# A transformer layer on eight cores: transposes moved from TensorE to DMA, and the third block's first norm moved in time and between engines

## The chip, the cores and the metric

The kernel runs on all 8 cores of one Trainium2 chip. Every core runs the same program on its own tokens and reads its own copy of the weights from HBM. The metric is the device time of one execution in microseconds (us), which is that of the slowest core. A core has five engines that run their own instruction streams and meet only at semaphores: PE (TensorE, matrix products), DVE (VectorE), ACT (ScalarE), POOL (GpSimd) and SP (SyncE, which here only starts transfers).

## What is computed

One layer for two request groups. Each core takes 1,536 tokens: 1,024 of one "sample" sequence and two "prompt" sequences of 256. The reference, cut to what matters:

```python
h = rmsnorm(x, n1) * (1 + scale1) + shift1            # six modulation vectors from silu(cond) @ w_ada
xf, q, k, v = split(h @ w_in, [256, 1024, 1792])      # D = 1024; 6 heads of 2 x 64; v 6 x 128
q, k = rmsnorm per 64 columns; sample tokens get an axial rotary embedding
k_all, v_all = concat(k, cached 512 keys) for the sample   # prompts: their own 256 keys
a = softmax(q1 @ k1.T / 8) - lam * softmax(q2 @ k2.T / 8)  # per head, then o = a @ v
o = rmsnorm(o, subg) * (1 - lam_init)                 # per token and head, over 128 columns
x = x + gate1 * (concat(fourier_mix(xf), o) @ w_out)
h2 = rmsnorm(x, n2) * (1 + scale2) + shift2
x = x + gate2 * ((silu(conv3(h2 @ w_gate)) * (h2 @ w_up)) @ w_down)   # D_FF = 2816
```

The outputs are y, and the keys and values of the prompts.

## The kernel before

Activations lie transposed: 128 of the 1,024 features on the partitions, tokens along the free dimension, in three blocks of 512 tokens (0 and 1 are the sample, 2 the prompts). Every engine's stream is written out by hand, with semaphore waits; nothing is scheduled by a compiler. So the order in the code is the order on the engine, and a wait holds up all that stands behind it on that engine.

**Projection.** 42 units, each 8 matmuls of 128x512 for one chunk of 128 output columns and one block (line 515). Their order is the list `order`, an entry being (chunk, block). Chunks 0 and 1 are the Fourier input, 2 to 7 the queries, 8 to 13 the keys. Step t of a common loop holds, on each engine, the work of unit t, t-1 or t-3: the square on ACT (L928), the mean of squares on PE (L524), its logarithm and exponential on ACT (L935, L937), the normalising multiply on DVE (L1165), and for sample units a cast and a multiply by the cosine on POOL (L1426, L1431), a product with a permutation on PE (L531) and two DVE operations (L1176, L1179). A unit may overwrite a PSUM bank only when the multiply L1165 of the unit four before it is done.

The input norm of blocks 2 and 0 is done before the loop. That of the third block, block 1, is done inside it by tables: `sq1_at`, `rstd1_at` and `xn1_at` say at which step the squares, the reciprocal root (ACT, L887, L889) and the scaling of two of the eight feature chunks (DVE, L1119) stand; `h_dve`, `h_act` and `h_pool` say which engine applies the modulation to which chunk (DVE L1129, POOL L1413). Unit 16 is the first that reads block 1. `T_V` gives the steps of the value products (L613, L615), `T_UH` and `T_U` those of the Fourier mixing (L540, L555).

**Attention.** 156 steps. Step t computes the scores of 128 keys against 512 queries for both halves of a head (PE L710, L711, two of four PSUM banks in turn), ACT takes the exponential of 128x1024 (L1023), and two steps later PE adds the weighted values, 8 matmuls of 128x129 (L731), with tokens on the output partitions. 18 groups (head by 512 queries) finish one after the other; `end_step[g]` is the step of a group's last weighted values. DVE then copies the sums out of banks 4 to 6 (`evict`, L1226 to L1230), combines the halves (`combine`, L1243), and after a sum of squares and ACT's logarithm and exponential scales the rows into `on_r` (`scaled`, L1259). The rows have tokens on the partitions and the output projection needs features there, so PE multiplies them with the identity (`transposes`, 4 matmuls, L688, into bank 7) and DVE copies bank 7 to `mixT` with the factor of the norm's weight (`to_mix`, L1264). `on_r` has two buffers.

Bank 7 also serves 16 modulation products (`ada_quarter`, L661, evicted by L1269), the output projection of block 2 in 8 units of 3+3+2 matmuls (`out_proj`, L671, evicted by `residual`, L1280, and squared on ACT, L1015), and one sum of squares (`sumsq2_all`, L680). Their steps are worked out by a small planner in the code: `ada_step`, `tr_step`, `op_parts`, `ss_parts`. A sorted list of keys, `fin_order`, sets the order of DVE's work over all of attention, among it the second norm of block 2, 8 chunks (`h2`, L1295 and L1298).

**Tail and feed-forward.** After the last step PE does the output projection of blocks 0 and 1 in 8 units each (L778), with the sums of squares (L771) between; the unit m of a block waits for the residual of unit m-3. Then the gate and up products (L818, L829) and the down product (L867).

**Transfers.** POOL's queue carries all weight loads. SP's queue carries the first loads, the stores of new keys and values (L1532, L1538) and the stores of y.

Of the kernel before, what the change touches and what calls it, by code (L numbers as in the profile page):

```python
# [24 lines left out]
def build_nc():  # L25
# [13 lines left out]
    lamv = din("lamv", [1, 256])  # L39
    w_ada = din("w_ada", [24, 128, 8, 256])  # L40
# [5 lines left out]
    c_bf = din("c_bf", [128, 4, 128], BF16)  # L46
# [10 lines left out]
    with es:  # L57
# [12 lines left out]
        cbf = sb("cbf", [128, 4, 128], BF16)  # L70
        blk64, ones_bf, ident, perm = cbf[:, 0, :], cbf[:, 1, :], cbf[:, 2, :], cbf[:, 3, :]
# [4 lines left out]
        lam_t = sb("lam_t", [128, 8])  # L76
        epsc = sb("epsc", [128, 1])
# [10 lines left out]
        def carve(off, shape, dt=F32):  # L88
# [94 lines left out]
        sgs = lam_t[:, 6:7]  # L183
# [3 lines left out]
        d_vec, d_cbf, d_lamb = [sem("d_" + n) for n in ("vec", "cbf", "lamb")]  # L187
# [28 lines left out]
        h_p = sem("h_p")  # L216
# [8 lines left out]
        f_on, f_tr, f_ok = sem("f_on"), sem("f_tr"), sem("f_ok")  # L225
# [15 lines left out]
            (10, 0), (11, 2), (10, 1), (11, 0), (11, 1), (12, 2), (12, 0), (12, 1), (13, 0), (13, 1), (13, 2)]  # L241
# [40 lines left out]
        rstd1_at = {9: 2}  # L282
        xn1_at = {9: (2, 0, 1), 10: (2, 1, 2), 11: (2, 2, 3), 12: (2, 3, 4)}
        h1_at = {10: (2, 0, 1), 11: (2, 1, 2), 12: (2, 2, 3), 13: (2, 3, 4)}


        T_UH, T_U, T_POS, T_PR = 19, 19, (24, 26), 28
        T_V = (16, 17, 18, 23, 25, 27, 30, 32, 34, 36, 39, 42)
        T_END = NU + 3
# [37 lines left out]
        LN_AFTER, TR_AFTER = 8, 11  # L327
# [8 lines left out]
        taken = list(ada_step)  # L336
        tr_step = [0] * NG
        for g in range(p_last + 1):
            t = end_step[g] + TR_AFTER
            while t in two_av or any(abs(t - u) < 2 for u in taken):  # L340
                t += 1
            tr_step[g] = t
            taken.append(t)
        op_parts = []
        g, t = p_last + 1, tr_step[p_last] + 2
        while g < NG - 1 or len(op_parts) < 9:
            if t in two_av:
                t += 1
            elif g < NG - 1 and t >= end_step[g] + TR_AFTER:
                tr_step[g] = t  # L350
                g, t = g + 1, t + 2
            elif len(op_parts) < 9:
# [3 lines left out]
            else:  # L356
                t += 1
# [1318 lines left out]
```

## Time and profile before

| | |
|---|---|
| time, median of 3 runs | 766.84 us (766.23 to 767.02) |
| the profiled execution | 768.1 us |
| its span on the slowest core (core 2) | 767.1 us |
| spans of the other cores | 761.2 to 766.2 us |
| PE busy | 692.0 us, 90% of the span |
| DVE, ACT, POOL busy | 380.6, 356.6, 135.3 us |
| projection, first unit to first score (core 2) | 53.6 to 198.3 us |
| attention, to the first unit of the tail | 198.3 to 385.5 us |
| tail, to the first gate product of blocks 0 and 1 | 385.5 to 430.6 us |
| feed-forward, to the end | 430.6 to 767.1 us |

Times in the profile are counted from the span's start on core 2. A row of the time line gives start and duration of an instruction, or of several merged ones (x8), and in brackets how long its engine had been idle and which instruction released it.

### The profile page before, as it was taken

Reading aid. Unit: us, or ns where it says so; the run is one execution under the profiler, and the core shown is the slowest. Engines: PE = TensorE matmul, PEld = TensorE weight load, DVE = VectorE, ACT = ScalarE, POOL = GpSimd, SP = SyncE. Lnnn points to the kernel's source line nnn. Section 1 sums busy time; section 2 is a strip of 40 time slices with the busy share of each in tenths; the row PEclk is TensorE's granted clock in tenths of the full one; section 3 lists DMA queues with packets and bytes.
Section 4 is the critical chain, followed back from the end, with each engine's and each line's share of the span. In section 5 each row is a group of like instructions: output and inputs, shape, how many; then the busy total and the mean of one; then the engine's idle time right before and its main releaser. Section 6 shows DMA issues by size and latency. Waiting matters only on the chain.

```text
span 767.1 us, 13221 instructions; the slowest of 8 cores (761.2 to 767.1 us)
## 1 busy us (share of the span) xinstructions
PE 692.0 (90%) x4522; PEld 344.1 (45%) x4522; DVE 380.6 (50%) x676; ACT 356.6 (46%) x466; POOL 135.3 (18%) x184
## 2 busy tenths in 40 slices
PE   1439789999898998999799999999999999999998
PEld 0114344454466665555444444444444444444443
DVE  0342635565467767444676755555555555211111
ACT  2327645455798899888724533333333323000000
POOL 6001625355322213010013001110011000000000
PEclk9999999999999999999989999999999999999999
DMA  8999812912396619500009903223333122311111
GB/s 232 160 202 212 173 42 57 205 47 107 65 159 101 110 26 185 120 3 1 1 1 162 155 0 56 45 40 55 55 56 56 29 47 38 79 66 58 52 61 55
DMA packets 29600, 64.64 MB, mean 84 GB/s; under 512 B 5344, under 2 KB 12896, under 8 KB 28384
## 3 DMA queue, kind: packets, MB, share of 16 engines
q0 software_dynamic: 20640, 50.34, 36.5%
q1 hardware_dynamic: 8896, 13.46, 5.1%
q8 instruction: 39, 0.64, 0.4%
q14 instruction: 25, 0.20, 0.1%
HBM read 93.15 MB, written 9.44 MB: 134 GB/s over the span
## 4 chain that ended last, share of the span: by engine, by line
PE 73%; DVE 7%; ACT 6%; issue 5%; DMA 5%; POOL 1%; DVEq 0%; ACTq 0%; POOLq 0%
PE ps_all L867 15%; PE ps_all L818 14%; PE ps_all L829 14%; PE ps_all L515 8%; PE ps_all L731 7%; DMA arena<-w_ada 5%; PE ps_all L710 4%; ACT arena L1023 4%; PE ps_all L615 3%; PE ps_all L778 3%; PE ps_all L671 2%; DVE arena L1295 2%; PE ps_all L613 1%; DVE arena L1243 1%; PE ps_all L524 1%
## 5 line engine op out<-in xcount | busy, mean ns | idle before, releaser
L1023 ACT ACTIVATE arena<-ps_all 128x1024 bf16<-128x1024 f32 x156 | 151.3, 1025 | 18.9 <-PE ps_all L711 18.3
L867 PE MATMUL ps_all<-arena 128*128 128x512 bf16 x528 | 114.1, 379 | 0.0
L829 PE MATMUL ps_all<-arena 128*128 128x512 bf16 x504 | 112.4, 379 | 0.8 <-DVE arena L1366 0.8
L818 PE MATMUL ps_all<-arena 128*128 128x512 bf16 x504 | 112.4, 379 | 0.7 <-DVE arena L1308 0.7
L731 PE MATMUL ps_all<-arena 128*128 128x129 bf16 x1248 | 96.9, 223 | 2.2 <-ACT arena L1023 2.1
L731 PEld LDWEIGHTS ps_all<-arena 128*128 128x128 bf16 x1248 | 72.3, 99 | 34.2 <-issue 33.7
L515 PE MATMUL ps_all<-arena 128*128 128x512 bf16 x336 | 83.2, 394 | 4.0 <-DVE arena L1129 4.0
L867 PEld LDWEIGHTS ps_all<-arena 128*128 128x128 bf16 x528 | 51.6, 98 | 62.4 <-issue 0.3
L829 PEld LDWEIGHTS ps_all<-arena 128*128 128x128 bf16 x504 | 49.2, 98 | 60.5 <-issue 1.2
L818 PEld LDWEIGHTS ps_all<-arena 128*128 128x128 bf16 x504 | 49.2, 98 | 60.4 <-issue 1.2
L1076 ACT ACTIVATE arena<-arena 128x1536 f32<-128x1536 f32 (+1 forms) x22 | 31.3, 1424 | 84.4 <-DVE arena L1369 75.6
L710 PE MATMUL ps_all<-arena 64*128 64x512 bf16 (+1 forms) x168 | 60.1, 370 | 6.5 <-ACT arena L1023 5.4
L1380 DVE SCALAR_TENSOR_TENSOR arena<-ps_all,mods,arena 128x512 f32<-128x512 f32 x24 | 18.0, 751 | 93.6 <-PE ps_all L867 93.6
L711 PE MATMUL ps_all<-arena 64*128 64x512 bf16 (+1 forms) x168 | 60.6, 373 | 0.0
L1373 DVE TENSOR_TENSOR arena<-arena,ps_all 128x512 bf16<-128x512 f32 x63 | 39.6, 683 | 37.2 <-ACT arena L1076 37.2
L1362 DVE SCALAR_TENSOR_TENSOR arena<-ps_all,vec,arena 128x1023 f32<-128x1023 f32 x22 | 28.2, 1282 | 58.6 <-ACT arena L1073 55.9
L515 PEld LDWEIGHTS ps_all<-arena 128*128 128x128 bf16 x336 | 33.3, 101 | 45.1 <-issue 10.9
L1068 ACT ACTIVATE arena<-ps_all,vec 128x1024 f32<-128x1024 f32 x22 | 26.5, 1202 | 48.5 <-PE ps_all L818 48.5
L1165 DVE SCALAR_TENSOR_TENSOR arena<-ps_all,vec,arena 128x512 f32<-128x512 f32 (+1 forms) x36 | 26.9, 747 | 41.0 <-ACT arena L937 41.0
L1498 POOL DMA_DIRECT2D arena<-w_gate x19 | 10.4, 547 | 162.8 <-PE ps_all L829 153.4
L1492 POOL TENSOR_TENSOR arena<-arena 128x512 f32<-128x512 f32 x18 | 19.0, 1056 | 107.9 <-DVE arena L1243 107.9
L928 ACT ACTIVATE arena<-ps_all 128x512 bf16<-128x512 f32 x36 | 21.4, 596 | 35.7 <-PE ps_all L515 35.4
(156 smaller groups left out, 808.1 us busy)
## 6 DMA issues: line engine op xcount, KB each, us to landing
arena<-w_ada POOLq DMA_DIRECT2D x24, 512.0 KB, 7.6
arena<-xT POOLq DMA_DIRECT2D x3, 2048.0 KB, 10.6
yT<-arena SPq DMA_DIRECT2D x24, 256.0 KB, 2.0
arena<-w_gate POOLq DMA_DIRECT2D x22, 256.0 KB, 3.9
arena<-w_up POOLq DMA_DIRECT2D x22, 256.0 KB, 5.2
arena<-w_down POOLq DMA_DIRECT2D x8, 704.0 KB, 7.7
arena<-xT POOLq DMA_DIRECT2D x8, 512.0 KB, 35.6
arena<-w_in POOLq DMA_DIRECT2D x3, 1024.0 KB, 33.7
```

Of the source, the lines that this page charges most:

```text
L515: ins = h.matmul(bank(pj_banks[u % 4]), win_slots[g][:, k, mc * 128:(mc + 1) * 128], hT[:, k, b * 512:(b + 1) * 512], start=(k == 0), stop ...
L710: h.matmul(bank(pr[0], n, c0), kt[0:64, :], q[0:64, :], start=True, stop=True)
L711: ins = h.matmul(bank(pr[1], n, c0), kt[64:128, :], q[64:128, :], start=True, stop=True)
L731: ins = h.matmul(o_region(r), E[:, r // 4, qb * 128:(qb + 1) * 128], v_tile(g, ti, qb), start=first and r % 3 == 0, stop=last, skip_group_ ...
L818: ins = h.matmul(bank(ffn_bank(f, b)), wg(f)[:, k, :], hT[:, k, b * 512:(b + 1) * 512], start=(k == 0), stop=(k == 7))
L829: ins = h.matmul(bank(ffn_bank(f, 3 + b)), wu(f)[:, k, :], hT[:, k, b * 512:(b + 1) * 512], start=(k == 0), stop=(k == 7))
L867: ins = h.matmul(bank(down_bank(j)), wd[d_][:, f, :], uT[:, f, b * 512:(b + 1) * 512], start=(f == 0), stop=(f == NFC - 1))
L1023: h.activation(out=E.rearrange("p c n -> p (c n)"), in_=ps_all[:, pr[0] * 512: pr[0] * 512 + 1024], func=AF.Exp, scale=0.125).then_inc(e_o ...
L1076: h.activation(out=t1[:, 0:cols], in_=t1[:, 0:cols], func=AF.Silu).then_inc(si_ok, 1)
L1165: h.scalar_tensor_tensor(out=dst, in0=src_, scalar=gcol, in1=ln_r[v % 2], op0=ALU.mult, op1=ALU.mult).then_inc(qn_ok, 1)
L1362: h.scalar_tensor_tensor(out=t1[:, 1:1024], in0=gs[:, 0:1023], scalar=w0, in1=t1[:, 1:1024], op0=ALU.mult, op1=ALU.add).then_inc(cv_ok, 1)
L1373: h.tensor_tensor(out=uT[:, f, b * 512:(b + 1) * 512], in0=t1[:, b * 512:(b + 1) * 512], in1=bank(ffn_bank(f, 3 + b)), op=ALU.mult).then_i ...
```

## The change

In the projection:

- the reciprocal root and the scaling of block 1 stand one step earlier (`rstd1_at` 9 to 8, `xn1_at` 9..12 to 8..11), and all eight chunks are modulated by DVE, in the same step as their scaling; POOL does none;
- the small Fourier product (`fourier_halves`, L540) moves from step 19 to step 18, ahead of that step's rotation; what waited for its copy on ACT at step 19 (`fourier_channels(0)`) now waits for a value copy, and the third value product waits for it instead;
- key unit (12, 2) of the prompts moves from before (12, 0) to behind (13, 1), so that the last two units need no rotation.

In attention:

- PE's `transposes` and DVE's `to_mix` are gone, with their place in bank 7. `scaled` multiplies by the row factor and by the norm's weight in one operation per 128 columns (4 of 128x128 where there was one of 128x512); the weight is loaded once, broadcast to all partitions;
- SP issues one transposing transfer per group, SBUF to SBUF, 128x512 bf16 (128 KB), from `on_r` to `mixT`: 18 in all. `f_ok` becomes two semaphores. `scaled(g)` waits for the transfer of group g-2;
- the planner places the 8 output projections of block 2 at steps 101 to 131 (before: 99 to 138), four steps apart, and the sum of squares at 135 to 138 (before: 142 to 144). The second norm's `h2` keys follow: 141.5 to 152.0 (before: 147.5 to 158.0).

In the tail, the last group is turned by a transfer as well; the first unit of block 1 waits for it.

```diff
+    sgv = din("sgv", [1, 128])
+        sgr = sb("sgr", [128, 128])
-            (10, 0), (11, 2), (10, 1), (11, 0), (11, 1), (12, 2), (12, 0), (12, 1), (13, 0), (13, 1), (13, 2)]
+            (10, 0), (11, 2), (10, 1), (11, 0), (11, 1), (12, 0), (12, 1), (13, 0), (13, 1), (12, 2), (13, 2)]
-        h_dve = [(0, 2, 3, 5, 6), (0, 2, 3, 5, 6), (3, 6)]
+        h_dve = [(0, 2, 3, 5, 6), (0, 2, 3, 5, 6), tuple(range(8))]
-        h_pool = [(), (), (0, 1, 2, 4, 5, 7)]
-        rstd1_at = {9: 2}
-        xn1_at = {9: (2, 0, 1), 10: (2, 1, 2), 11: (2, 2, 3), 12: (2, 3, 4)}
+        rstd1_at = {8: 2}
+        xn1_at = {8: (2, 0, 1), 9: (2, 1, 2), 10: (2, 2, 3), 11: (2, 3, 4)}
-        T_UH, T_U, T_POS, T_PR = 19, 19, (24, 26), 28
+        T_UH, T_U, T_POS, T_PR = 18, 19, (24, 26), 28
...
-        LN_AFTER, TR_AFTER = 8, 11
+        LN_AFTER, MIX_AFTER = 8, 15
+        t = end_step[p_last] + MIX_AFTER
+        while len(op_parts) < 9:
...
             def fourier_channels(i):
                 if i == 0:
-                    h.wait_ge(uh_ok, 1)
+                    h.wait_ge(v_eva, 3)
...
+                if n == 2:
+                    h.wait_ge(uh_ok, 1)
...
+            def mixed_ready(g):
+                h.wait_ge(f_ok[0], 16 * (g // 2 + 1))
+                if g > 0:
+                    h.wait_ge(f_ok[1], 16 * ((g + 1) // 2))
...
                     bank7_free(("op", j))
-                    h.wait_ge(f_ok, p_last + 1)
+                    mixed_ready(p_last)
...
-            def transposes(g):
-                h.wait_ge(f_on, g + 1)
-                bank7_free(("tr", g))
-                for qb in range(4):
-                    ins = h.matmul(bank(7, 128, qb * 128), on_r[g % 2][:, qb, :], ident, start=True, stop=True)
-                ins.then_inc(f_tr, 1)
...
             def scaled(g):
-                h.tensor_tensor(out=on_r[s_], in0=w_r[s_], in1=tsc[s_].unsqueeze(2).to_broadcast([128, 4, 128]), op=ALU.mult).then_inc(f_on, 1)
-            def to_mix(g):
-                h.wait_ge(f_tr, g + 1)
-                h.tensor_scalar(out=mixT[:, 2 + hh, q0:q0 + 512], in0=bank(7), scalar1=sgs, scalar2=None, op0=ALU.mult).then_inc(f_ok, 1)
+                if g >= 2:
+                    h.wait_ge(f_ok[s_], 16 * (g // 2))
+                for qb in range(4):
+                    h.scalar_tensor_tensor(out=on_r[s_][:, qb, :], in0=w_r[s_][:, qb, :], scalar=tsc[s_][:, qb:qb + 1], in1=sgr[:],
+                                           op0=ALU.mult, op1=ALU.mult).then_inc(f_on, 1)
...
-            h.wait_ge(f_ok, NG)
+            mixed_ready(NG - 1)
             for m in range(8):
                 out_proj_unit(2, m)
...
+            def transpose_rows(g):
+                kind, hh, q0 = groups[g]
+                h.wait_ge(f_on, 4 * g + 4)
+                if g >= 2:
+                    h.wait_ge(f_ok[g % 2], 16 * (g // 2))
+                h.dma_start_transpose(out=mixT[:, 2 + hh, q0:q0 + 512].rearrange("p (a b) -> p a b", a=4),
+                                      in_=on_r[g % 2].rearrange("p a b -> p (a b)")).then_inc(f_ok[g % 2], 16)
```

How the streams read at three places. Names are the program's memory areas; `arena` is the large SBUF area, `ps_all` PSUM. First DVE in the projection at steps 8 to 11, where the norm of block 1 (L1119 and L1129 before, L1094 and L1104 in the changed kernel) stands among the units' multiplies (L1165, now L1140) and rotations (L1176, L1179). Before:

```order
L1165 SCALAR_TENSOR_TENSOR arena<-ps_all,vec,arena 128x512
L1119 TENSOR_TENSOR arena<-arena 128x1024
L1165 SCALAR_TENSOR_TENSOR arena<-ps_all,vec,arena 128x512
L1119 TENSOR_TENSOR arena<-arena 128x1024
L1129 TENSOR_SCALAR arena<-arena,G,mods 128x512
L1165 SCALAR_TENSOR_TENSOR arena<-ps_all,vec,arena 128x512
L1119 TENSOR_TENSOR arena<-arena 128x1024
L1176 TENSOR_TENSOR arena<-ps_all,arena 128x512
L1179 TENSOR_TENSOR arena<-arena 128x512
```

and now:

```order
L1094 TENSOR_TENSOR arena<-arena 128x1024
L1104 TENSOR_SCALAR arena<-arena,G,mods 128x512 x2
L1140 SCALAR_TENSOR_TENSOR arena<-ps_all,vec,arena 128x512
L1094 TENSOR_TENSOR arena<-arena 128x1024
L1104 TENSOR_SCALAR arena<-arena,G,mods 128x512 x2
```

Each scaling is now followed by both modulations, and the first stands ahead of unit 8's multiply.

Second, DVE at the end of attention. L1295 and L1298 are the chunks of block 2's second norm (now L1271, L1274), L1257 and L1259 the scaling of group 16 (now L1232, L1239), L1226 the first copy of group 17 (now L1201). Before:

```order
L1295 TENSOR_TENSOR arena<-arena 128x512
L1298 TENSOR_SCALAR arena<-arena,G,mods 128x512
L1257 TENSOR_TENSOR arena<-arena 128x4
L1259 TENSOR_TENSOR arena<-arena 128x512
L1295 TENSOR_TENSOR arena<-arena 128x512
L1298 TENSOR_SCALAR arena<-arena,G,mods 128x512
L1264 TENSOR_SCALAR arena<-ps_all,lam_t 128x512
L1295 TENSOR_TENSOR arena<-arena 128x512
L1298 TENSOR_SCALAR arena<-arena,G,mods 128x512
L1226 COPY arena<-ps_all 128x387
```

and now:

```order
L1224 TENSOR_REDUCE arena<-arena 128x4
L1227 TENSOR_TENSOR arena<-arena 128x4
L1271 TENSOR_TENSOR arena<-arena 128x512
L1274 TENSOR_SCALAR arena<-arena,G,mods 128x512
L1232 TENSOR_TENSOR arena<-arena 128x4
L1239 SCALAR_TENSOR_TENSOR arena<-arena,sgr 128x128 x4
L1201 COPY arena<-ps_all 128x387
```

The last chunk stands ahead of the scaling of group 16, where two stood behind it, and the copy L1264 is gone.

Third, PE at the same place: weighted values (L731, now L711), the product with the identity (L688), the tail's units (L778, now L756). Before:

```order
L710 MATMUL ps_all<-arena 128x512
L711 MATMUL ps_all<-arena 128x512
L731 MATMUL ps_all<-arena 128x129 x24
L688 MATMUL ps_all<-cbf,arena 128x128 x4
L731 MATMUL ps_all<-arena 128x129 x8
L778 MATMUL ps_all<-arena 128x512 x24
```

and now:

```order
L690 MATMUL ps_all<-arena 128x512
L691 MATMUL ps_all<-arena 128x512
L711 MATMUL ps_all<-arena 128x129 x32
L756 MATMUL ps_all<-arena 128x512 x24
L749 MATMUL ps_all<-arena,cbf 128x512
```

Nothing stands between the last weighted values and the tail.

## Rows read from the trace of the kernel before

**Rows 1.** The page, part 4: shares of the chain that ended last, by engine.

```profile
PE 73%; DVE 7%; ACT 6%; issue 5%; DMA 5%; POOL 1%; DVEq 0%; ACTq 0%; POOLq 0%
```

**Rows 2.** The chain in order of time: start us, us, what.

```profile
383.35 0.70 DVE arena L1259
385.75 7.42 PE ps_all L778 x24
393.38 1.73 PE ps_all L778 x8
```

**Rows 3.** Waits of PE, 60 to 400 us: total us, times, longest us.

```profile
PE ps_all L688 <- DVE arena L1259: 4.1, 2, 4.0
PE ps_all L531 <- POOL arena L1426: 3.5, 2, 2.6
...
PE ps_all L555 <- ACT uh L964: 2.0, 1, 2.0
PE ps_all L671 <- DVE arena L1264: 1.2, 1, 1.2
...
PE ps_all L688 <- DVE mods L1269: 1.0, 2, 0.8
```

**Rows 4.** Time line, projection around block 1's norm: start us, us, instruction.

```profile
50.11 4.66 DVE L1129 TENSOR_SCALAR arena<-arena,G,mods 128x512 bf16<-128x512 f32 x10 [0.18 <-DVE mods L1105]
...
86.38 4.79 POOL L1413 TENSOR_SCALAR arena<-arena,G,mods 128x512 bf16<-128x512 f32 x3
...
89.48 1.21 DVE L1119 TENSOR_TENSOR arena<-arena 128x1024 f32<-128x1024 f32 x1
...
91.37 0.73 DVE L1165 SCALAR_TENSOR_TENSOR arena<-ps_all,vec,arena 128x512 bf16<-128x512 f32 x1
...
92.16 0.38 PE L531 MATMUL ps_all<-arena,cbf 128*128 128x512 bf16 x1 [2.55 <-POOL arena L1426]
...
98.71 0.69 ACT L935 ACTIVATE arena<-ps_all,epsc 128x512 f32<-128x512 f32 x1
...
99.49 0.63 ACT L937 ACTIVATE arena<-arena 128x512 f32<-128x512 f32 x1
```

**Rows 5.** Time line, last rotation and first weighted values.

```profile
200.37 0.68 DVE L1176 TENSOR_TENSOR arena<-ps_all,arena 128x512 f32<-128x512 f32 x1
...
201.62 0.61 PE L731 MATMUL ps_all<-arena 128*128 128x129 bf16 x8 [1.29 <-ACT arena L1023]
```

**Rows 6.** Time line, attention: a run of exponentials, one unit product, one square.

```profile
205.70 13.40 ACT L1023 ACTIVATE arena<-ps_all 128x1024 bf16<-128x1024 f32 x14 [0.50 <-PE ps_all L711]
...
327.23 0.39 PE L688 MATMUL ps_all<-cbf,arena 128*128 128x128 bf16 x4
...
327.55 0.39 PE L710 MATMUL ps_all<-arena 64*128 64x512 bf16 x1
...
341.33 0.64 ACT L1015 ACTIVATE arena<-arena 128x512 bf16<-128x512 f32 x1
```

**Rows 7.** Time line, end of attention.

```profile
380.37 0.69 DVE L1295 TENSOR_TENSOR arena<-arena 128x512 f32<-128x512 f32 x1
...
381.82 0.69 DVE L1295 TENSOR_TENSOR arena<-arena 128x512 f32<-128x512 f32 x1
...
384.30 0.58 PE L688 MATMUL ps_all<-cbf,arena 128*128 128x128 bf16 x4 [3.95 <-DVE arena L1259]
```

**Rows 8.** Stretches: length, busy us by engine, granted clock, DMA share, GB/s.

```profile
130.00:140.00 10.00, 9.86 (x53) 4.63 (x52) 5.36 (x9) 5.02 (x10) 4.42 (x6) 1.00 1.28 176
```

```profile
305.00:310.00 5.00, 4.25 (x44) 2.29 (x41) 3.50 (x7) 4.78 (x7) 0.00 (x0) 1.00 0.96 266
...
385.00:390.00 5.00, 5.00 (x18) 2.16 (x17) 4.62 (x13) 0.00 (x0) 0.00 (x0) 0.50 0.01 3
```

**Rows 9.** SP's key stores L1532: times to landing of six; the one of 130:140.

```profile
DMA to landing us min/median/max: 2.0/2.0/8.5
...
nkT<-arena SPq DMA_DIRECT2D x1, 256.0 KB, 8.5
```

More of the change, by code:

```diff
@@ L224, in build_nc @@
         f_ss, f_vv, f_ln, f_rs, f_t = sem("f_ss"), sem("f_vv"), sem("f_ln"), sem("f_rs"), sem("f_t")
-        f_on, f_tr, f_ok = sem("f_on"), sem("f_tr"), sem("f_ok")
+        f_on, sg_ok = sem("f_on"), sem("sg_ok")
+        f_ok = [sem("f_ok%d" % i) for i in range(2)]
         op_mm, x1_ok, sq2_ok, ss2_mm = sem("op_mm"), sem("x1_ok"), sem("sq2_ok"), sem("ss2_mm")
@@ L335, in build_nc @@
         assert len(set(ada_step)) == 16
[L336 to L343, printed above, removed]
         op_parts = []
-        g, t = p_last + 1, tr_step[p_last] + 2
-        while g < NG - 1 or len(op_parts) < 9:
+        t = end_step[p_last] + MIX_AFTER
+        while len(op_parts) < 9:
             if t in two_av:
                 t += 1
[L349 to L352, printed above, removed]
+            else:
                 parts = [u for u in range(t, t + 5) if u not in two_av][:3]
@@ L372, in build_nc @@
                            + [(end_step[g] + LN_AFTER + 1.5, "on", g) for g in range(NG - 1)]
-                           + [(tr_step[g] + 0.5, "mix", g) for g in range(NG - 1)]
                            + [(ada_step[n] + 0.5, "ada", n) for n in range(16)]
@@ L1323, in dve_program @@
                     scaled(g)
-                elif what == "mix":
-                    to_mix(g)
                 elif what == "ada":
@@ L1340, in dve_program @@
                     scaled(NG - 1)
-                if m == 5:
-                    to_mix(NG - 1)
             for m in range(8):
@@ L1405, in pool_program @@
             load_win(2)
-            def h_on_pool(i, q0, q1):
-                b = n1_blocks[i]
-                cnd = 0 if b < 2 else 1
-                for k in h_pool[i]:
-                    if q0 <= k // 2 < q1:
-                        h.wait_ge(xn_ok, 4 * i + k // 2 + 1)
-                        h.tensor_scalar(out=hT[:, k, b * 512:(b + 1) * 512], in0=x[b][:, k, :], scalar1=G1[:, k, cnd:cnd + 1],
-                                        scalar2=mods[:, 0, k, cnd:cnd + 1], op0=ALU.mult, op1=ALU.add).then_inc(h_p, 1)
             def reload_x(b):
@@ L1547, in sp_program @@
                 store_keys(hh)
+            def transpose_rows(g):
[5 more added lines that the diff above has]
+                                      in_=on_r[g % 2].rearrange("p a b -> p (a b)")).then_inc(f_ok[g % 2], 16)
+            for g in range(NG):
+                transpose_rows(g)
             for j in range(24):
@@ L1579, in _consts @@
     perm[partner, p] = 1.0
-    cbf = np.stack([blk, ones, ident, perm], 1).astype(bf)
+    cbf = np.stack([blk, ones, perm], 1).astype(bf)
     t = np.arange(1024)
```

52 lines of the change are left out of this document (18 added, 34 removed).

## The prediction

> **What bounds the kernel now.** I read the chain first, then PE's waits, then the time line where they lie. PE holds 73% of the chain [rows 1]; from the first gate product to the end PE does not wait, so some 336 us of the span cannot change and all of the question lies before it. There PE has few waits, and the list names them [rows 3]: about 4 us for the scaling L1259, 3.5 for POOL's cast L1426, 2.0 for a small copy on ACT, 1.2 for `to_mix`, 1.0 for the modulation eviction L1269. The reader should see that five of these belong to what the change touches. In attention ACT is the second bound: 14 exponentials in a row take 13.40 us, 0.96 each with its waits [rows 6], and PE's own work per step is close to that, so whatever comes on top in a step, on either engine, tends to lengthen it.
>
> **The end of attention** is the largest term. DVE works through the second norm's chunks at 1.45 us each [rows 7], the scaling of group 16 stands among them, and PE, whose next instruction is the unit product of that group, stands for 3.95 us [rows 7]. After it the granted clock is 0.50, the level of 1.2 GHz, in 385 to 390 [rows 8], and the tail's first 24 matmuls take 7.42 us where 8 take 1.73 in the next line, so 24 would take 5.19 [rows 2]: 2.2 lost. Without the product PE goes on to the last weighted values and to the tail. These need the last exponential, which ends about 0.2 us after PE began to wait; the gain is 3.95 + 0.3 (the product itself) - 0.2 = 4.0, plus 2.2 for the clock. What is late next is DVE, since its work is still the same queue. The `h2` chunks now start about 6 steps earlier, behind ACT's logarithm of step 138, and in them stand the scaling of group 15, which waits for its own root, and the copies of group 16. I lay them end to end: two chunks, the scaling, two chunks, copies. The copies then come about 1 us after PE wants the banks at step 148: -0.7. The last chunk and the scaling of group 16 end about 1.7 us after the last weighted values, so the residual that frees the tail's fourth unit comes about 0.9 late. The sum of squares at step 135 asks for the square of step 134, 0.64 long [rows 6]: -0.4. Net of the end: 6.2 - 2.0 = **4.2** (bounds 2 and 6.5).
>
> **Unit products and `to_mix` in the other steps.** 17 more products of four matmuls, 0.32 us from the start of one to the start of the next score [rows 6], are 5.4 us of PE, but most stand in steps that ACT sets. What certainly goes is the 1.0 us in which PE waited for L1269 only because bank 7 is shared [rows 3], less where a modulation product waits there itself. I add 1.3 for products that fell in steps where PE was already behind: **2.3** (bounds 0.8 and 5.4). DVE loses 18 copies of about 0.74 and gains 0.45 in each scaling; that is not on the path outside the end and is set at nothing. If that cover went it would be a gain.
>
> **Output projection of block 2.** The same 24 + 3 parts stand in other steps. Seven of the eight squares on ACT (0.64 [rows 6]) now fall in steps that PE sets, against four before: about +1.5. But unit 3 now begins at step 113, three steps after group 13 ended. Its bank is freed by a residual that stands behind that group's copies and combination on DVE. The same picture exists before at step 125, where `to_mix` stood in that place and PE waited 1.2 [rows 3]; it stays there, with the residual in the copy's stead, and a second one appears at 113: -1.2. Net **0.3** (bounds -1.5 and 2).
>
> **The third block's norm.** PE waits 2.55 us for the cast of unit 11 because POOL first does three modulations, 4.79 us [rows 4]. In the change DVE does them: per step one L1119 and two L1129. From L1119 to the multiply behind it there are 1.89 us with one modulation between [rows 4]; a further one adds 0.47 (ten in 4.66 [rows 4]), so 2.36. Starting at 77.1, when ACT's root can be ready one step sooner, DVE is busy without a pause: four such groups, the multiplies at 0.66 and one rotation at 1.4 put the multiply of unit 11 at 89.95 instead of 88.8, which is later, but POOL casts it at once: the rotation comes at 91.5 instead of 92.16. So the wait moves from POOL to DVE and **0.65** is left. A clock that holds after the shorter wait could give as much as the 2.2 above, which I don't count. Bounds -1 and 2.9.
>
> **The small Fourier product.** Its copy on ACT stood behind a square and behind L935 and L937, 0.69 and 0.63 [rows 4]; PE waited 2.0 [rows 3]. At step 18 no logarithm stands between, since unit 17 is a Fourier unit. PE waits there for about 0.9, before the third value product: **1.1** (bounds 0 and 2).
>
> **The last units.** The first weighted values wait for L1176 of the last rotation, 200.37 + 0.68 [rows 5], and follow at 201.62. With two units behind the last rotation, the latest is DVE's multiply of unit 41 and the value copy, at about 200.4: **0.8** (bounds 0.2 and 2). The first exponential itself hardly moves, as it waits for ACT's own last logarithm.
>
> **The transfers** are what the trace does not show. Call L the time from SP's issue to landing. The nearest rows are SP's stores of 256 KB: 2.0 us with free queues, 8.5 at a DMA share of 1.28 [rows 8, 9]. A transposing transfer of 128 KB moves half of that in smaller pieces, so I bound L between 1.5 and 12 with free queues and take 3. Two deadlines count. (a) Unit 0 of block 2 at step 101 needs group 11. Its scaling ends about 3 us into exponential 94, and PE comes to the unit about 7.6 us into it, so 4.4 us are covered. Just there the output weights, x and gate weights are landing, DMA share 0.96 [rows 8]. With the loaded store's price, scaled to between 6 and 8.5, PE waits 1.6 to 4.1 us. I take 2.6, and 1.0 for a clock that falls half of the times after such a gap (a gap of that size cost 2.2 at the end of attention): **-3.6** (bounds 0 and -9). (b) The last group in the tail, queues free: its scaling ends some 4.4 us before PE comes to block 1's first unit, so L up to 4.4 costs nothing. The other groups have a dozen steps.
>
> The Trainium skill, VectorE: DVE Perf Modes, The three transpose paths, gives 1309 ns for a 128x128 bf16 transpose by DMA against 390 ns on TensorE, and advises TensorE if PSUM will do as the destination. This speaks against the change; four such blocks one after the other would be an estimate of 5.2 us, and the sum by it would be 1.6 us worse at the two deadlines. Advanced Engine Details and Errata of the Trainium skill, X-Bar Transpose (TRN2), says transposing DMAs are as fast as regular ones, by which the loaded store alone would decide. No row here shows either.
>
> **Sum.** 4.2 + 2.3 + 0.3 + 0.65 + 1.1 + 0.8 = 9.35, and 0.2 for the tail, where DVE and PE each have a little less: 9.55. Less 3.6: 5.95 us. The profiled execution took 768.1 us for a span of 767.1, 1.3 above the median; its sum is 762.15, and against the median of the runs 766.84 - 5.95 = **760.9**. Before the gate product of blocks 0 and 1 nothing else is late: the weights for it are asked for when the last `to_mix` is done, with over 30 us to spare.
>
> **Rivals.** (1) *No wait at step 101*: the transfer slips between POOL's packets and lands within 4.4 us. For it: it is half the store's size; against: one store took 8.5. Then 9.55: 757.3. (2) *The transfer is slow by itself*, above 4.4 us with free queues. Then both deadlines miss, each with the 2.2 of the clock: 9.55 - 2(L - 4.4) - 4.4 is zero at L = 7.0. From there on the kernel is slower; at L = 10 it loses 6.0, so 773 us. For it: unknown size of pieces; against: the stores at 2.0. (3) *The gains cover each other*: ACT's chain in attention, DVE at its end and in the projection take up what PE leaves; only the 2.2 of clock and some 2 of the stand remain, and the wait at 101 takes most: 765.5. For it: DVE is full in 372 to 388, and in the projection from 77 to 93.
>
> **Chances.** Forecast 0.42, rival 1 0.23, rival 3 0.18, rival 2 0.17 (two thirds of it slower). This kernel's measurement can tell about 0.2%, 1.5 us, from no change. Faster by more: all of the forecast and rival 1 and half of rival 3, 0.74; within: 0.13; slower: 0.13. The range takes in rival 1 with some luck in the clock, 755.5, and reaches up over rival 3 to the mild part of rival 2, 768.
>
> **What the profile would show.** No PE wait before the tail's first unit, clock 1.00 there, and some 4 us less from step 144 to the tail's fourth unit; a PE wait before L671's successor at step 101, of L less 4.4, whose releaser is a transfer; PE waits of about 1.2 at steps 113 and 125 for DVE; in the projection a PE wait of some 2.5 for the cast of unit 11, with DVE instead of POOL busy ahead of it; no wait of 2.0 for the small copy. The prediction is wrong if the transfers land in over 7.0 us with free queues, or if the end of attention finds DVE so late that PE still waits 3 us or more at the tail's fourth unit.

## The result: 1.9% slower, and the profile after

The changed kernel takes 781.56 us (median of 4 runs, 779.89 to 785.12) against 766.93 before: ratio 1.0188, interval 1.0170 to 1.0206, so 14.6 us slower. The forecast was 760.9, the range ended at 768.0.

The profiled execution took 785.12 us; its slowest core is core 7, span 784.1, and the others span 772.2 to 781.5. The page of the changed kernel, its head and the shares of the chain, against [rows 1]:

```profile
span 784.1 us, 13141 instructions; the slowest of 8 cores (772.2 to 784.1 us)
...
PE 70%; DMA 9%; DVE 7%; ACT 6%; issue 5%; POOL 1%; DVEq 0%; ACTq 0%; POOLq 0%; SPq 0%
```

DMA has risen from 5% to 9% of the chain, some 30 us more (the shares are rounded) in a chain 17 longer. Waits of PE of the changed kernel, core 7, 60 to 420 us (total us, times, longest), to be set against [rows 3]:

```profile
PE ps_all L711 <- DVE arena L1201: 14.2, 3, 13.0
...
PE ps_all L512 <- POOL arena L1389: 4.6, 2, 3.0
...
PE ps_all L658 <- DVE arena L1256: 1.0, 2, 0.5
```

The wait of 4.0 for the scaling at the end of attention is gone, that of 2.0 for the small copy too, and the two waits of the output projection for a residual, which I had at 1.2 each, are 0.5 each. But one wait of 13.0 us is new: weighted values (L711) for a copy of the sums on DVE (L1201). DVE itself waits in the same stretch for the transposing transfers. Its time line, core 7, around that wait (start us, us, instruction, idle time and its releaser), and PE's:

```profile
319.93 1.14 DVE L1239 SCALAR_TENSOR_TENSOR arena<-arena,sgr 128x128 bf16<-128x128 f32 x4 [11.94 <-DMA arena<-arena]
320.98 0.16 DVE L1232 TENSOR_TENSOR arena<-arena 128x4 f32<-128x4 f32 x1
325.58 1.14 DVE L1239 SCALAR_TENSOR_TENSOR arena<-arena,sgr 128x128 bf16<-128x128 f32 x4 [4.44 <-DMA arena<-arena]
326.64 0.55 DVE L1201 COPY arena<-ps_all 128x387 f32<-128x387 f32 x1
```

```profile
327.34 2.05 PE L711 MATMUL ps_all<-arena 128*128 128x129 bf16 x16 [13.02 <-DVE arena L1201]
```

The two scalings are those of groups 10 and 11. Each may write its buffer `on_r` only when the transfer of group 8 or 9 has read it. SP issued these two at 294.1 and 296.5, right behind POOL's loads of the output weights and of x of block 0, 2 MB each:

```profile
292.10 0.59 POOL L1444 DMA_DIRECT2D arena<-w_out  x1 [2.28 <-PE ps_all L648]
292.69 0.54 POOL L1380 DMA_DIRECT2D arena<-xT  x1
```

Behind the scalings on DVE stands the copy of group 12, and behind that copy PE's first weighted values of group 13. What the eighteen transfers took from issue to landing (minimum, median, maximum), and how the stretch looks (length, busy us of PE, PE's weight load, DVE, ACT, POOL; granted clock, DMA share, GB/s):

```profile
  DVE arena L1239: 16.4, 2
...
DMA to landing us min/median/max: 2.4/2.4/29.0
```

```profile
310.00:315.00 5.00, 3.31 (x34) 1.86 (x32) 0.00 (x0) 5.00 (x7) 0.00 (x0) 1.00 0.96 296
315.00:320.00 5.00, 0.00 (x0) 0.00 (x0) 0.07 (x1) 0.62 (x1) 0.00 (x0) 0.58 1.08 180
320.00:325.00 5.00, 0.00 (x0) 0.00 (x0) 1.14 (x5) 0.00 (x0) 0.00 (x0) 0.50 1.14 201
325.00:330.00 5.00, 2.66 (x20) 1.74 (x21) 4.05 (x14) 0.00 (x0) 0.00 (x0) 0.50 0.17 32
```

With free queues a transfer takes 2.4 us, less than the 3 I took. The two issued under the load took 26 and 29 (on the other cores 22 to 26 and 26 to 29). Those of groups 0 and 1, issued at 226.4 and 229.3 beside other loads, took 12.5 and 10.2, and nothing waited for them. From 315.6 to 325.6 no engine computes but DVE, for 1.2 us, and PE resumes at a granted clock of 0.50, the level of 1.2 GHz.

The end of attention answers to [rows 2]: the tail's first 24 matmuls follow the last weighted values at once and take 5.18 us instead of 7.42. The chain of the changed kernel, core 7:

```profile
404.25 0.61 PE ps_all L711 x8
404.86 5.18 PE ps_all L756 x24
410.26 1.73 PE ps_all L756 x8
```

An account over all cores. Lengths of stages in us, mean of the eight cores, from the starts of the instructions in the trace (e0 is the first exponential, e90 exponential 90):

```
                 first unit      ..e0  ..e90  ..e100  ..e110  ..e140  ..tail  ..gate 0  ..end
before                 51.6     144.6  101.2    10.7    13.4    37.8    23.8      44.6  336.5
changed                54.7     143.6  101.2    10.2    27.7    41.5    19.1      42.5  336.9
```

The first column is the time at which the first projection unit starts. So: the start +3.1, the projection up to the first exponential -1.0, exponentials 100 to 110 +14.3, 110 to 140 +3.7, the end of attention -4.7, the tail -2.1, the rest -0.1; together 13.2 for the mean of the cores.

### The profile page after: what moved, and what is told of

It is laid out like the page before. It is cut to its first block, busy times and chain, and to the rows that moved or that the text cites. A ratio compares the mean times of both kernels' runs of the same rounds, so it can differ in the third digit from the quotient of the medians.

```text
span 784.1 us, 13141 instructions; the slowest of 8 cores (772.2 to 784.1 us)
## 1 busy us (share of the span) xinstructions
PE 693.3 (88%) x4450; PEld 343.3 (44%) x4450; DVE 379.4 (48%) x718; ACT 356.3 (45%) x466; POOL 128.6 (16%) x178
## 4 chain that ended last, share of the span: by engine, by line
PE 70%; DMA 9%; DVE 7%; ACT 6%; issue 5%; POOL 1%; DVEq 0%; ACTq 0%; POOLq 0%; SPq 0%
PE ps_all L843 15%; PE ps_all L794 13%; PE ps_all L805 13%; PE ps_all L496 8%; PE ps_all L711 6%; DMA arena<-w_ada 6%; ACT arena L997 4%; DMA arena<-arena 4%; PE ps_all L690 3%; PE ps_all L598 3%; PE ps_all L756 2%; PE ps_all L658 2%; PE ps_all L596 1%; DVE arena L1271 1%; PE ps_all L505 1%
## 5 line engine op out<-in xcount | busy, mean ns | idle before, releaser
L711 PE MATMUL ps_all<-arena 128*128 128x129 bf16 x1248 | 101.6, 229 | 18.0 <-DVE arena L1201 14.2
L711 PEld LDWEIGHTS ps_all<-arena 128*128 128x128 bf16 x1248 | 75.7, 101 | 52.5 <-issue 51.9
L843 PEld LDWEIGHTS ps_all<-arena 128*128 128x128 bf16 x528 | 51.6, 98 | 62.4 <-issue 0.3
L794 PEld LDWEIGHTS ps_all<-arena 128*128 128x128 bf16 x504 | 49.2, 98 | 60.8 <-issue 1.5
L805 PEld LDWEIGHTS ps_all<-arena 128*128 128x128 bf16 x504 | 49.2, 98 | 60.5 <-issue 1.2
L690 PE MATMUL ps_all<-arena 64*128 64x512 bf16 (+1 forms) x168 | 62.2, 382 | 9.7 <-ACT arena L997 7.9
L691 PE MATMUL ps_all<-arena 64*128 64x512 bf16 (+1 forms) x168 | 62.9, 386 | 0.0
L496 PEld LDWEIGHTS ps_all<-arena 128*128 128x128 bf16 x336 | 33.2, 100 | 44.5 <-issue 10.3
L1140 DVE SCALAR_TENSOR_TENSOR arena<-ps_all,vec,arena 128x512 f32<-128x512 f32 (+1 forms) x36 | 26.9, 748 | 29.2 <-ACT arena L913 27.6
```

Source lines behind the costliest of these rows:

```text
L496: ins = h.matmul(bank(pj_banks[u % 4]), win_slots[g][:, k, mc * 128:(mc + 1) * 128], hT[:, k, b * 512:(b + 1) * 512], start=(k == 0), stop ...
L690: h.matmul(bank(pr[0], n, c0), kt[0:64, :], q[0:64, :], start=True, stop=True)
L691: ins = h.matmul(bank(pr[1], n, c0), kt[64:128, :], q[64:128, :], start=True, stop=True)
L711: ins = h.matmul(o_region(r), E[:, r // 4, qb * 128:(qb + 1) * 128], v_tile(g, ti, qb), start=first and r % 3 == 0, stop=last, skip_group_ ...
L794: ins = h.matmul(bank(ffn_bank(f, b)), wg(f)[:, k, :], hT[:, k, b * 512:(b + 1) * 512], start=(k == 0), stop=(k == 7))
L805: ins = h.matmul(bank(ffn_bank(f, 3 + b)), wu(f)[:, k, :], hT[:, k, b * 512:(b + 1) * 512], start=(k == 0), stop=(k == 7))
```

## The experiments

My theory after the two traces was A: the transfers of two groups share the DMA engines, piece by piece, with POOL's loads, and DVE and then PE wait for them. Its rivals were B, that bytes in flight alone count, and C, that DVE is late from the order of its work or from the earlier output projections. The runs are compared by the ratio to the kernel before, measured beside it on the same chip, as the chips differ by half a per cent.

**1. The transfers and what they meet.** *small_pieces*:

```diff
-                    h.dma_start(out=wout, in_=w_out).then_inc(d_wout, 16)
+                    for k in range(8):
+                        h.dma_start(out=wout[:, k, :], in_=w_out[:, k, :]).then_inc(d_wout, 16)
...
             def reload_x(b):
+                if b == 0:
+                    for k in range(8):
+                        h.dma_start(out=x[b][:, k, :], in_=xT[:, b, k, :]).then_inc(d_xr[b], 16)
```

> The changed kernel, with the two 2 MB loads that POOL issues just ahead of the transfers of groups 10 and 11 (output weights and x of block 0) cut by feature chunk into 8 loads each, so that a piece is 2 KB per partition where it was 16 KB; same bytes, same places, nothing left out. Theory A (pieces): the transposing transfers share each DMA engine piece by piece with POOL's queue, so each of their small pieces waits for one piece of 16 KB, 0.84 to 1.7 us. With 2 KB pieces of about 0.15 to 0.25 us the first of the two lands some 7 us after its issue instead of 26, DVE's waits of 12 and 4 us for it at the scaling go, PE's wait of 11 to 13 us for the copy L1201 goes: 13 to 15 us faster than the changed kernel, 765 to 769 us. Rival B (load): any load of 4 MB in that time delays the transfers by what it moves, whatever the pieces: no more than 2 us faster, 779 or more. Rival C (order): DVE is late there because of the order of its work or of the early output projections: no change, 781.

(These expectations, and those of the next three runs, name group 10, or 10 and 11. The issue times above show that the transfers under the load are those of groups 8 and 9; groups 10 and 11 are the ones whose scaling waits for them.)

Measured: ratio 1.0149 (1.0132 to 1.0167), 779.2 us, 3.0 us faster than the changed kernel by the ratios, not 13. By the time alone B, with its 2 at most, came nearer than A; by the landings it did not. With the same bytes ahead, the transfer of group 8 lands 13.7 us after its issue instead of 26, and the longest landing is 18.3 instead of 29.0. Waits in its trace, core 6, 300 to 330 us:

```profile
PE ps_all L658 <- DMA arena<-arena: 8.2, 1, 8.2
...
DVE arena L1239 <- DMA arena<-arena: 4.6, 1, 4.6
...
PE ps_all L711 <- DVE arena L1201: 2.3, 1, 2.3
```

DVE's 16.4 have become 4.6, and PE waits somewhere else instead: 8.2 us at the output projection of step 101, for group 11. That is the place which the prediction priced. Group 11's transfer, issued at 314.0, takes 12.0 us beside the rest of the 5.5 MB.

*x_late*: `reload_x(0)` moved behind the fourth output projection.

> The changed kernel, with the load of x of block 0 (2 MB) moved from right behind the output weights to behind the fourth output projection of block 2, some 20 steps later; nothing left out. Theory A (pieces of 16 KB): half of the large pieces are gone, 8 per engine of 1.7 us are left, then the gate and up weights in pieces of 2 KB at 0.155 us, so the transfer of group 10 lands about 19 us after its issue instead of 26, PE's wait of 11 to 13 us shrinks to 4 to 7: 6 to 8 us faster than the changed kernel, 773 to 776 us. Rival B (bytes): the same direction, by the share of bytes (2 MB of 5.5 MB moved) about 26 times 0.64, 17 us to landing, 773 too; it is told from A by small_pieces alone. Rival C (order): 781.

Measured: 1.0112 (1.0095 to 1.0129), 776.6 us, 5.8 us faster than the changed kernel; longest landing 23.7, DVE waits 11.1 for transfers. The amount of load counts, as both A and B say.

*late_loads*: both the x load and the early gate and up weights later.

```diff
-                            + [(ada_step[15] + 2 + f, "gux", f) for f in range(NX)])
+                            + [(end_step[-1] - 40.0, "xr0", 0)]
+                            + [(end_step[-1] - 38.0 + f, "gux", f) for f in range(NX)])
...
-                    reload_x(0)
+                elif what == "xr0":
+                    h.wait_ge(op_mm, 4)
+                    reload_x(0)
```

> The changed kernel, with the load of x of block 0 and the first gate and up weights (3.5 MB together) moved behind the fourth output projection of block 2; the output weights stay where they are, in pieces of 16 KB. Nothing left out. Theory A (each engine takes one piece of POOL's queue for one of SP's): 8 pieces of 1.7 us per engine are left ahead, 14 us; the transfer of group 10 lands 14 to 17 us after its issue, DVE waits 1 to 3 us for it, PE 2 to 5 at step 101 for that of group 11. Exponentials 100 to 110, 26 to 29 us in the changed kernel and 13.4 before, take 16 to 19: 768 to 772. Rival B (what the transfer shares is bytes per second): 2 MB of the 5.5 MB are left, the same lateness in this run, and the next run the same as this one. Rival C (order): the stretch stays above 24.

Measured: 0.9961 (0.9945 to 0.9978), 768.1 us beside 771.0 for the kernel before on that chip: 17.4 us faster than the changed kernel by the ratios, and faster than the kernel before. DVE's only wait for a transfer in the load's time, core 0, and the landings:

```profile
307.99 1.14 DVE L1240 SCALAR_TENSOR_TENSOR arena<-arena,sgr 128x128 bf16<-128x128 f32 x4 [3.16 <-DMA arena<-arena]
```

```profile
DMA to landing us min/median/max: 2.4/3.0/17.0
```

Exponentials 100 to 110 take 13.7 us in the mean of the cores, where 16 to 19 were expected and 13.4 were measured before, and PE does not wait at step 101. The order of DVE's work and of the output projections is that of the changed kernel here, so rival C is out for the 14 us. This shows the cause of the loss: the transfers under the load, at two doors, DVE's buffer and step 101. The kernel before with its loads moved in the same way was not run, so what the move is worth without the transfers is not shown.

*late_loads_small*: the same with the output weights in eight loads.

> As late_loads, and the output weights in 8 loads of 2 KB pieces. Theory A: an engine has 34 pieces of a transfer to place between pieces of 0.2 us, so 7 us each, and 5 us until the first piece starts (as small_pieces showed): group 10 lands some 11 us after its issue, when DVE asks for it, group 11 by 303 to 305, before PE comes to step 101. No wait of DVE at the scaling, none of PE at step 101, exponentials 100 to 110 in 13.5 to 14.5: 764 to 767. Rival B: as late_loads. If the early output projections cost by themselves, the stretch from exponential 110 to 140, 41.4 us in the changed kernel and 37.8 before, stays above 40.

Measured: 0.9961 (0.9944 to 0.9978). The longest landing is 13.9 instead of 17.0 and DVE no longer waits for it, but the 3 us of DVE were not on the path, so the time is the same, not the 764 to 767 expected. Rival B forecast just this; it is told from A by the landings and by the pieces below. Exponentials 110 to 140 stay at 41.5, over the 40 that were to show a cost of the early output projections by themselves.

*How the queues share.* The transfer records of these traces, pieces that started in a stretch by queue, with their mean size and duration:

```
kernel, core            stretch us   POOL's queue            SP's queue
changed, 7              298 to 306    75 x 16384 B, 1.62 us    63 x 256 B, 0.03 us
changed, 7              306 to 314   143 x 14551 B, 0.85 us   145 x 256 B, 0.02 us
changed, 7              314 to 324   839 x  2105 B, 0.18 us   840 x 245 B, 0.03 us
changed, 7              342 to 344     0                      544 x 241 B, 0.02 us
small_pieces, 6         298 to 308   786 x  1856 B, 0.19 us   786 x 246 B, 0.04 us
late_loads, 0           298 to 304    58 x 16384 B, 1.67 us    56 x 256 B, 0.03 us
late_loads, 0           304 to 310    18 x  1824 B, 0.14 us  1012 x 240 B, 0.03 us
```

As long as both have work, one piece of the one goes with one of the other, whatever their size; a transfer is 544 pieces, 512 of 256 bytes and 32 of 4, which makes 34 per DMA engine. Where POOL's queue is empty a transfer is through in 1 to 2 us. By bytes (rival B) 256 against 16384 would never come out as 63 against 75. What A had wrong is the price with small pieces: from the issue at 291.9 to the first piece at 296.9 pass 5 us, and the two transfers go one behind the other, to 304.6 and 311.8. The Trainium skill, DMA: Bandwidth & Descriptors, Queues, rings and completion order, says that each DMA engine takes turns between the queues for which it has work, a whole packet at a time, typically 9 to 17 descriptors. The counts agree with the turns. They go piece for piece, so either each piece of the trace is a whole packet, or the measurement differs from the page there; no run tells which.

**2. The parts of the change.** *att_only* is the change without its edits to the projection, *proj_only* those edits alone.

> The attention and tail part of the change alone (transposing transfers, scaling by row factor and weight, the planner's places) with the projection as before; nothing left out. Theory A: it carries the whole loss and the gain of the end, so about what the changed kernel has plus what the projection part gives, 0 to 2 us: 780 to 784. Rival D (the projection part has shifted the loads into each other, or costs by itself): 775 or less.

Measured: 1.0202 (1.0187 to 1.0217), 783.0 us: the whole loss is there.

> The projection part of the change alone (block 1's norm a step sooner and on VectorE, small Fourier product at step 18, key unit (12, 2) behind (13, 1)), attention as before; nothing left out. By my sum (0.65 + 1.1 + 0.8) 2.5 us faster than before, 764.3; by the trace of the changed kernel, where PE waits 3.0 for the cast of unit 11 against 2.6 and the stage from the first unit to the first score is 1.0 to 1.3 us shorter, about 1.1 faster: 765.7. Rival D: slower than before by over 1 us.

Measured: 0.9971 (0.9960 to 0.9981), 765.2 us, 2.2 us faster than before (1.5 to 3.1). In its trace the projection up to the first exponential is 1.2 us shorter in the mean of the cores (up to the first score 2.3), and exponentials 0 to 90 take 99.6 us instead of 101.2. There time at a granted clock of 0.50 between 195 and 260 us is 17 us over the eight cores, 34 before.

*old_norm* is late_factor (below) with block 1's norm as before the change.

> late_factor with the norm of block 1 as it was before (reciprocal root at step 9, six of eight modulations on POOL); the small Fourier product at step 18 and the unit order as in the change. In the changed kernel unit 16, the first of block 1, begins 1.1 us later than before, counted from the first unit, since one pair of modulations took 2.05 us beside POOL's cast where others take 1.00. Theory K (the norm part by itself is a loss of 1 us): this is 0.5 to 1.5 us faster than late_factor. Rival M (what it loses by unit 16 is made up by later waits, as between units 20 and 40, where DVE and ACT set the pace): no difference beyond 0.3 us.

Measured: 0.9941 (0.9929 to 0.9953), late_factor 0.9940: the norm's part is worth nothing, to some 1 us either way. Unit 16 begins 1.3 us earlier without it (core 5, counted from the first unit: 42.42 against 43.69) and the first exponential 0.9 in the mean of the cores; of that, 0.6 is given back in exponentials 0 to 100. Why its price was off, in the changed kernel, core 7:

```profile
84.17 1.22 DVE L1094 TENSOR_TENSOR arena<-arena 128x1024 f32<-128x1024 f32 x1
84.44 1.41 POOL L1389 CAST arena<-arena 128x512 bf16<-128x512 f32 x1 [12.53 <-DVE arena L1140]
...
85.49 2.05 DVE L1104 TENSOR_SCALAR arena<-arena,G,mods 128x512 bf16<-128x512 f32 x2
85.81 1.44 POOL L1394 TENSOR_TENSOR arena<-arena 128x512 f32<-128x512 f32 x1
...
89.44 1.00 DVE L1104 TENSOR_SCALAR arena<-arena,G,mods 128x512 bf16<-128x512 f32 x2
...
92.69 0.61 POOL L1389 CAST arena<-arena 128x512 bf16<-128x512 f32 x1 [5.44 <-DVE arena L1140]
93.27 1.27 POOL L1394 TENSOR_TENSOR arena<-arena 128x512 f32<-128x512 f32 x1
...
93.56 0.38 PE L512 MATMUL ps_all<-arena,cbf 128*128 128x512 bf16 x1 [3.03 <-POOL arena L1389]
```

POOL's cast runs mostly beside DVE's scaling L1094 and takes 1.41 us where a later one takes 0.61. The pair of modulations runs beside the cast's end and POOL's product with the cosine (L1394, 1.44 against 1.27 later) and takes 2.05 us, the others 1.00; it is so on all eight cores. The Trainium skill, SBUF — State Buffer, Who interferes with whom, says that DVE in a two-port mode and GpSimd lock each other out of a shared port pair, and that a DVE instruction with two inputs in SBUF contends with a GpSimd one that reads SBUF. The longer durations on both engines agree, though no run here shows the mode of these modulations or took POOL's work away to prove the cause.

**3. The start.** *before_with_load* is the kernel before with the one extra load:

```diff
             h.dma_start(out=lamb, in_=lamv.partition_broadcast(128)).then_inc(d_lamb, 16)
+            h.dma_start(out=sgr, in_=sgv.partition_broadcast(128)).then_inc(d_sg, 16)
```

> The kernel before, with nothing but that 64 KB broadcast load added at the same place of SP's queue, into SBUF that nobody reads. Theory G: the first projection unit starts at about 54.3, and the kernel is 2 to 3 us slower than before (ratio 1.003 to 1.004). Rival H: 1.000.

Measured: 1.0036 (1.0024 to 1.0048), 770.1 us against 767.2, 2.9 us for 64 KB. The first unit starts at 54.5 in the mean of the cores (52.6 to 55.8), 51.6 before. The load's row of the issues:

```profile
arena<-sgv SPq DMA_DIRECT2D x1, 64.0 KB, 23.4
```

*late_factor* is late_loads with this load moved to the end of SP's stores of keys, and its multiplication into `scaled(0)`:

```diff
-            h.dma_start(out=sgr[:], in_=sgv.partition_broadcast(128)).then_inc(d_sg, 16)
...
+            h.dma_start(out=sgr[:], in_=sgv.partition_broadcast(128)).then_inc(d_sg, 16)
             for g in range(NG):
                 transpose_rows(g)
```

> late_loads (the changed kernel with 3.5 MB of loads behind the fourth output projection) and, besides, the small broadcast load of the norm's weight (64 KB, 128 copies of one row of 512 bytes) moved from the program's start to the start of attention, with its factor multiplied in just ahead of the first scaling. Nothing left out. Theory G (the extra load at the start holds up the loads that PE waits for): in all six traces with that load the first projection unit starts at 54.0 to 54.7 us in the mean of the eight cores, in the two without at 51.3 and 51.6; so it starts at 51 to 52 here, and the ratio to the kernel before falls from 0.9961 to about 0.9925 (2.7 us). Rival H (the difference is another chip or start): the first unit stays at 54 or more, ratio 0.996.

Measured: 0.9940 (0.9927 to 0.9952), 762.8 us against 767.2, first unit at 51.8. So G holds, though the ratio fell by 0.0021 and not 0.0036, within the intervals. Its load row and page head:

```profile
sgr<-sgv SPq DMA_DIRECT2D x1, 64.0 KB, 5.9
```

```profile
span 761.6 us, 13142 instructions; the slowest of 8 cores (755.7 to 761.6 us)
```

This is the best version that was run: it beats the kernel before by 4.6 us and the changed one by 19. Why 64 KB delay the start by 2.9 us, whether by its 128 pieces of 512 bytes from one row of HBM or by its place in the queue, was not tried.

**4. The products as work.** *late_loads_filled*:

```diff
+                if t in dm_step:
+                    bank7_free(("dm", dm_step.index(t)))
+                    for qb in range(4):
+                        h.matmul(bank(7, 128, qb * 128), perm, ones_bf, start=True, stop=True)
```

> As late_loads_small, and PE does 12 dummy products of four 128x128 matmuls into bank 7, at the steps in which the kernel before had its products with the identity for groups 0 to 11; their result is read by nobody. It asks what these products were worth as work: in the changed kernel four of eight cores show more time at a granted clock of 0.50 between 200 and 250 us than before, where the products are gone. Theory E (without them PE idles enough for the clock to fall more often): half-clock time from 195 to 250, 34 us over the eight cores before and 41 to 58 in three runs without the products, is 34 or less, and the kernel is 0 to 2 us faster than late_loads_small. Rival F (chance of the start, not the products): half-clock time as without them, and the kernel 1 to 3 us slower for 12 times 0.2 to 0.3 us of PE.

Measured: 0.9968 (0.9952 to 0.9984) against 0.9961: twelve products of four matmuls cost nothing that can be told (the intervals allow -1 to +2 us). Time at the half clock between 195 and 260 us is 41 us over the eight cores with them, 44 without, 31 in late_loads and 58 in the changed kernel. So E is not borne out, and F's price isn't either; how often the clock falls in early attention differs from core to core by more than these edits do. It isn't free: exponentials 0 to 90 take 97.4 us on a core of the changed kernel with none of it and 105.6 on core 7, which has 13.6 us of it.

## Why the prediction was wrong

**The transfers** (predicted -3.6, bounds 0 and -9; measured some -14 between exponentials 100 and 110). The mechanism stood in the text, slow landings under the loads, and so did the right bound for free queues. Two things failed. First, the step "The other groups have a dozen steps": the scaling of group 10 needs the transfer of group 8, twelve steps or 13.9 us later, and this transfer took 26. The wait that the change adds on DVE, `scaled(g)` for g-2, was never priced, nor was what stands behind it: the copy of group 12 and PE's values of group 13. Second, the loaded price: L was scaled by bytes from a store that took 8.5 us at a DMA share of 1.28 ([rows 8, 9]). The share of busy time says how full the engines are, not with what. Ahead of these transfers stood pieces of 16 KB, each up to 1.6 us, and one transfer needs 34 turns per engine. The priced door, step 101, saw no wait at all in the changed kernel, since DVE's stall came first; in small_pieces, with DVE's wait short, it opened with 8.2 us.

Rival 2 had the right sign, slower, and the wrong condition: it asked for 7.0 us with free queues, where 2.4 were measured. So neither sign that the text named for being wrong came, as both left out a wait of DVE under the load. The chance for slower, 0.13, was also a little more than the two thirds of rival 2 that it was made of, 0.11. The second deadline, in the tail, cost nothing, as predicted for L up to 4.4.

The paragraph on the Trainium skill: by VectorE: DVE Perf Modes, The three transpose paths, four blocks were an estimate of 5.2 us; measured 2.4 for 128 KB. By Advanced Engine Details and Errata, X-Bar Transpose (TRN2), a transposing transfer is as fast as a regular one; 2.4 stands beside 2.0 for a regular one of twice the bytes, so for its size the transposing one is slower here. Neither price decided anything: the queue it shares did.

**The start** (not priced; measured 2.9 lost by before_with_load). The change's list named "the weight is loaded once, broadcast to all partitions", and I counted only the scaling's work. It falls into the 50 us before the first unit, in which PE waits 15.2 us for modulation weights and 22.4 for ACT before, 15.7 and 23.6 with the load; the way from the load to these waits was not followed.

**The end of attention and the tail** (4.2 and 0.2 predicted). Measured from exponential 140 to the first gate product: 68.4 before, 61.6 now, so 6.8. PE's wait, the products and the clock gave what was said. Of the 2.0 taken off, the 0.7 for the late copies came on all eight cores (the last line below); the square ahead of the sum of squares costs PE a wait of 1.0 where it cost 0.5 before, and that lies ahead of exponential 140; the 0.9 for the late residual did not come, since the 0.2 us ahead of the tail's fourth unit are a product of the sums of squares and no wait. The rest of the surplus is in part work that left this stretch: the sum of squares stood at steps 142 to 144 before.

```profile
PE ps_all L667 <- ACT arena L989: 1.0, 1, 1.0
...
PE ps_all L711 <- DVE arena L1201: 0.7, 1, 0.7
```

**The steps of attention** (2.3 for the products, 0.3 for the output projection). Not there: in late_factor, where nothing stalls, exponentials 0 to 100 take 2.5 us less than before and 100 to 140 take 3.9 more. The first part holds the clock's luck as well (20 us of half clock against 34). proj_only keeps the products and has 17 us of half clock; there exponentials 0 to 90 take 99.6, and 99.2 in late_factor without the products, so in these steps the products were worth little. The second is the term that was mis-sized: by the planner's tables 20 parts of output projection and sum of squares now stand at steps 110 to 139, 16 before, and 7 squares on ACT against 5. That these make the 3.7 us is argued from the tables; no run moved them back. The end's gain was bought partly here; together the end (7.0 there) and the steps gave 5.6 us in late_factor where 7.0 were forecast.

**The projection** (0.65 + 1.1 + 0.8 = 2.55; proj_only 2.2, with 1.2 of it in the stage itself). The sum came near, its terms did not, so that is in part luck: the norm's 0.65 is nothing, as one pair of modulations took 1.05 us more beside POOL and the wait for the cast of unit 11 grew from 2.6 to 3.0. The moved small Fourier product and the unit order carry the gain; the two were not run apart. The first score comes 2.3 us sooner, the first exponential only 1.2.

## What to carry to other kernels

Before a small transfer is put on a path, look at what the other queues send in the time between its issue and its deadline, for every buffer that it holds and not only for its consumer: here it gets one turn per piece of the other queue, so while that queue has work its time is its number of pieces per DMA engine times the duration of the other's. Move big loads away from such transfers, or cut them, before judging the idea: the same change is 1.9% slower with the loads where they were, and 0.6% faster with 3.5 MB and one load of 64 KB moved. And a small load added to a start that waits for weights is not small by its bytes: the one tried, 64 KB, cost 2.9 us.

## What the runs showed of the hardware

- A transposing transfer SBUF to SBUF of 128x512 bf16 takes 2.4 us from issue to landing with free queues, in 512 pieces of 256 bytes and 32 of 4, and 22 to 29 us beside 5.5 MB of loads, 4 MB of them issued 1 to 4 us earlier and in pieces of 16 KB. With these 4 MB in pieces of 2 KB two such transfers take 11 to 19 us.
- Two queues are served piece for piece: 839 against 840, 786 against 786 in 10 us.
- Under load the first piece of a transfer starts 5 us after its issue; with free queues the whole transfer is done in half of that.
- A pair of 128x512 modulations on DVE takes 1.00 us alone and 2.05 beside the end of a cast and a product of two inputs on POOL, on all eight cores.
- One broadcast load of 64 KB among the first loads makes the kernel before 2.9 us slower (ratio 1.0036, 1.0024 to 1.0048).
